# Interleaving gates and branches, and leaving six weight units unsplit, on the long cores of a hybrid decoder layer

**Profiler page.** The page is one execution under the profiler, slowest core; times in us unless marked ns, Lnnn a source line. Parts: engine busy times, 40 slices in busy tenths (PEclk is TensorE's granted clock), DMA queues, the critical chain, the costliest instruction groups (busy, mean ns, idle before and its releaser), DMA issues.

```text
span 505.1 us, 6830 instructions; the slowest of 8 cores (478.4 to 505.1 us)
## 1 busy us (share of the span) xinstructions
PE 479.3 (95%) x2780; PEld 421.0 (83%) x2780; DVE 305.9 (61%) x502; ACT 217.7 (43%) x276; POOL 12.2 (2%) x14
## 2 busy tenths in 40 slices
PE   5899999989999999999999999979997999999994
PEld 4899999977888988888888988758875899999983
DVE  2346965879985471732431697888994274444462
ACT  2237866771111302403011687777760453333331
POOL 0000000000000000000000000000322000000000
PEclk9999999989999999999999999989997999999998
DMA  8999800053000400080000799997996667899941
GB/s 238 325 372 314 306 1 0 1 183 151 0 1 0 158 10 1 8 325 1 0 2 0 259 418 419 363 358 284 395 370 249 245 221 302 342 293 354 328 137 47
DMA packets 18196, 98.26 MB, mean 195 GB/s; under 512 B 1860, under 2 KB 5836, under 8 KB 7280
## 3 DMA queue, kind: packets, MB, share of 16 engines
q1 hardware_dynamic: 18160, 97.77, 53.8%
HBM read 96.12 MB, written 1.64 MB: 194 GB/s over the span
## 4 chain that ended last, share of the span: by engine, by line
PE 68%; DVE 16%; ACT 7%; issue 3%; DMA 2%; POOL 2%; SPq 0%; DVEq 0%; ACTq 0%; POOLq 0%
PE ps L688 20%; PE ps L694 13%; PE ps L695 13%; PE ps L696 13%; DVE w_more_rest_late L1492 2%; DMA w_raw<-in_wts 2%; DVE w_rest L1492 2%; DVE w_lo_late L1492 2%; POOL va_late L1479 2%; ACT wh_late L1116 2%; PE ps L804 1%; DVE dec_late L1492 1%; PE ps L962 1%; PE ps L949 1%; PE ps L937 1%
## 5 line engine op out<-in xcount | busy, mean ns | idle before, releaser
L694 PE MATMUL ps<-w_hi_late,xh_hi_late 128*128 128x512 f32 x168 | 68.2, 406 | 1.4 <-DVE w_lo_late L1492 1.4
L1492 DVE TENSOR_TENSOR w_more_rest_late<-w_more_late,wh_late 128x2048 fp32r<-128x2048 f32 x25 | 57.8, 2321 | 15.1 <-ACT wh_late L1116 15.0
L696 PE MATMUL ps<-w_hi_late,xh_lo_late 128*128 128x512 f32 x168 | 66.2, 394 | 0.0
L695 PE MATMUL ps<-w_lo_late,xh_hi_late 128*128 128x512 f32 x168 | 66.0, 393 | 0.0
L1492 DVE TENSOR_TENSOR w_rest<-w_raw,wh_late 128x2048 fp32r<-128x2048 f32 x23 | 52.8, 2310 | 13.2 <-ACT wh_late L1116 13.2
L688 PE MATMUL ps<-xo,w_raw 128*128 128x128 f32 (+2 forms) x512 | 59.7, 278 | 0.0
L688 PEld LDWEIGHTS ps<-xo,w_raw 128*128 128x128 f32 x512 | 59.3, 191 | 0.3 <-issue 0.2
L1116 ACT ACTIVATE wh_late<-w_more_late 128x2048 fp32r<-128x2048 f32 x25 | 47.3, 1909 | 2.9 <-PE ps L696 2.5
L1116 ACT ACTIVATE wh_late<-w_raw 128x2048 fp32r<-128x2048 f32 x23 | 43.8, 1912 | 4.6 <-PE ps L696 3.5
L694 PEld LDWEIGHTS ps<-w_hi_late,xh_hi_late 128*128 128x128 f32 x168 | 32.0, 190 | 8.2 <-issue 2.2
L696 PEld LDWEIGHTS ps<-w_hi_late,xh_lo_late 128*128 128x128 f32 x168 | 31.9, 190 | 7.0
(11 more groups left out here) (324 smaller groups left out, 845.5 us busy)
## 6 DMA issues: line engine op xcount, KB each, us to landing
w_raw<-in_wts SPq DMA_DIRECT2D x50, 1024.0 KB, 8.8
w_more_late<-in_wts SPq DMA_DIRECT2D x35, 1024.0 KB, 9.1
xh_raw_late<-in_x_hist SPq DMA_DIRECT2D x4, 896.0 KB, 11.3
w_raw<-in_wts SPq DMA_DIRECT2D x4, 256.0 KB, 5.6
xo<-in_x_own SPq DMA_DIRECT2D x2, 350.0 KB, 4.7
x_late<-in_x_tok SPq DMA_DIRECT2D x1, 512.0 KB, 7.2
g_fin_late<-in_g_fin SPq DMA_DIRECT2D x1, 512.0 KB, 8.3
out_y_t<-hm_late SPq DMA_DIRECT2D x2, 256.0 KB
```

The lines of the kernel that those rows point to most:

```text
L694: pe.matmul(out, lh, rh, start=first, stop=False)
L695: pe.matmul(out, lh, rl, start=False, stop=False)
L696: return pe.matmul(out, ll, rh, start=False, stop=last)
L1492: return dve.tensor_tensor(out, x, y, op)
```

**Timings so far.**

| | us |
|---|---|
| time, median of 3 runs (lowest, highest) | 508.35 (507.87, 508.43) |
| the profiled execution's own time | 506.86 |
| its span, on core 5, the slowest | 505.1 |
| spans of the odd cores 1, 3, 5, 7 | 502.3, 504.4, 505.1, 502.0 |
| spans of the even cores 0, 2, 4, 6 | 478.4, 478.6, 479.5, 482.8 |
| core 5: TensorE / VectorE / ScalarE / GpSimd busy | 479.3 / 305.9 / 217.7 / 12.2 |
| core 5, 285 to 295 us: DMA share, GB/s | 1.01, 403 |
| core 5, 365 to 375 us: DMA share, GB/s | 1.01, 379 |

**Task.**

```python
proj = h @ w_in            # 1024 -> 10760: ..., ga, ..., ob, ..., gates (4 x 1024)
o_a = head_rms_norm(o_a, norm_hgrn) * silu(ga)
o_b = sigmoid(ob) * head_rms_norm(h_b, norm_mlstm)
proj_br = einsum('btnc,ncd->btnd', branches, w_branch)      # 4 x (512 -> 1024)
gate = sigmoid(gates.reshape(bt, t, 4, 1024))
merged = sum(gate * proj_br, axis=2)
out = merged @ w_out
x = x + out
x = x + square(relu(rms_norm(x) @ w_up)) @ w_down
```

**Change tried.** The tail's items go branch by branch and half by half: two gate units, then the branch unit that they gate. The sums over branches become `merge` items on VectorE, and GpSimd has none left. Six units (two of ga, four of the gates of the first branch, number 2) are no longer split: `plain` makes one float32 product for each k block from the unsplit tokens and the raw weights. Rounded weights get a fifth slot, `wh_more`, up to the MLP; `gS` shrinks from eight tiles to a ring of four.

```diff
@@ -47,9 +47,9 @@
 SLOTS = 4
 EXTRA = 5
 BR_ORDER = (2, 3, 0, 1)
-BR_JOBS = tuple((n, half) for half in range(2) for n in BR_ORDER)
 UP_AHEAD = 4
 WIDE_SLOTS = 4
+PLAIN = (("ga",), ("gt", 2, 0), ("gt", 2, 1))
 
 
 PAR = {}
@@ -121,31 +121,37 @@
 
 def wide_tail(units, items):
 
-    keys = [(("ga",), 2), (("ob",), 2)] + [(("gt", n, half), 2) for n in BR_ORDER for half in range(2)]
-    keys += [(("br", n, half), 1) for n, half in BR_JOBS]
-    parts = [(key, i, n) for key, n in keys for i in range(n)]
+    parts = [((name,), i, 2) for name in ("ga", "ob") for i in range(2)]
+    for n in BR_ORDER:
+        for half in range(2):
+            parts += [(("gt", n, half), 0, 2), (("gt", n, half), 1, 2), (("br", n, half), 0, 1)]
     parts += [(("out", half), i, 2) for i in range(2) for half in range(2)]
     c, d, a, b = BR_ORDER
     after = {(("ga",), 0): [("l_score",)], (("ob",), 0): [("l_state_b",)], (("gt", c, 0), 0): [("l_out_b",)],
-             (("gt", c, 1), 1): [("l_norm",)], (("gt", d, 0), 1): [("l_turn", 0)], (("gt", d, 1), 1): [("l_turn", 1)],
-             (("br", d, 1), 0): [("turn_m", 0)], (("out", 0), 0): [("turn_m", 1)],
+             (("gt", c, 1), 0): [("l_norm",)], (("br", c, 1), 0): [("l_turn", 0)], (("gt", d, 0), 1): [("l_turn", 1)],
+             (("gt", b, 1), 1): [("turn_m", 0)], (("out", 0), 0): [("turn_m", 1)],
              (("out", 1), 1): [("turn_x", 0), ("turn_x", 1)]}
     first = len(units) + 2
-
-    def split(n):
-        if n < len(parts):
-            items.append(("split_w", first + n))
+    splits = [("split_w", first + n) for n, (key, i, count) in enumerate(parts) if key not in PLAIN]
+
+    def split():
+        items.extend(splits[0:1])
+        del splits[0:1]
 
     for p in range(2):
-        split(p)
+        split()
         units.append(("qb", p))
         items.append(("unit", len(units) - 1))
-    split(2)
     for n, (key, i, count) in enumerate(parts):
-        split(n + 3)
+        if key not in PLAIN or n < 2:
+            split()
         units.append((key[0] + "_w",) + key[1:] + (i,))
-        items.append(("wide", key, i, count, first + n))
+        items.append(("plain" if key in PLAIN else "wide", key, i, count, first + n))
         items.extend(after.get((key, i), []))
+        if n and parts[n - 1][0][0] == "br" and parts[n - 1][0][1] != c and parts[n - 1][0] != ("br", b, 1):
+            items.append(("merge",) + parts[n - 1][0][1:])
+        if key == ("br", b, 1):
+            items.append(("merge", b, 1))
     base = len(units)
     order = [("up", 0), ("up", 1), ("down_w", 0), ("down_w", 1)]
     order += [(name, j) for j in range(2, FF // 256) for name in ("up", "down_w")]
@@ -323,8 +329,8 @@
 
     def job_of(it):
 
-        if it[0] == "wide":
-            return it[0:2]
+        if it[0] in ("wide", "plain"):
+            return "wide", it[1]
         if it[0] in ("up_a", "up_b"):
             return "unit", UNIT_AT["up", it[1]]
         if it[0] == "tile_a":
@@ -337,6 +343,15 @@
     SIDE = {it: n for n, it in enumerate([it for it in ITEMS if it[0] in SIDE_KINDS])}
     WIDE = {u: n for n, u in enumerate([it[1] for it in ITEMS if it[0] == "split_w"])}
     WIDE_LAST = {it[1]: WIDE[it[4]] for it in ITEMS if it[0] == "wide"}
+    plain = [it for it in ITEMS if it[0] == "plain"]
+    PLAIN_AT = {it[4]: n for n, it in enumerate(plain)}
+    PLAIN_LAST = {it[1]: n for n, it in enumerate(plain)}
+    ATTENTION = len([u for u in WIDE if UNITS[u][0] != "down_w"])
+    WIDE_SLOT = [n % (WIDE_SLOTS + 1) if n < ATTENTION else (n - ATTENTION) % WIDE_SLOTS for n in range(len(WIDE))]
+    WIDE_BEFORE = [max([m for m in range(n) if WIDE_SLOT[m] == WIDE_SLOT[n]], default=None) for n in range(len(WIDE))]
+    GATE = {it[1]: n for n, it in enumerate([it for it in ITEMS if it[0] in ("wide", "plain") and it[1][0] == "gt"
+                                             and it[2] == 0])}
+    GATES = list(GATE)
     HIST_LAST = [DONE["fa_hist", FT - 1, PARTS - 1]] + [DONE["tile", x, NH - 1] for x in ("ia", "kb", "vb")]
     if not ns:
         HIST_LAST[1] = DONE["own_tile", "ia"]
@@ -493,7 +508,8 @@
                     hm = sb(mlp, "hm", [P, KT, T])
                     u_hi, u_lo = [sb(mlp, n, [P, 4, 2, T], F32R) for n in ("u_hi", "u_lo")]
                     ur, u_t = [sb(mlp, n, [P, 2, 2, T]) for n in ("ur", "u_t")]
-                gS = sb(st, "gS", [P, 4, 2, 512])
+                gS = sb(st, "gS", [P, 4, 512])
+                wh_more = sb(st, "wh_more", [P, UNIT], F32R)
                 c_end = sb(st, "c_end", [P, H, P + 2])
                 with ExitStack() as mlp:
                     m_hi, m_lo = [sb(mlp, n, [P, KT, P], F32R) for n in ("m_hi", "m_lo")]
@@ -539,7 +555,11 @@
             return raw(u).rearrange("p (k n) -> p k n", k=nk)
 
         def wide_halves(u, nk):
-            return [x.rearrange("p (k n) -> p k n", k=nk) for x in (wh[:, WIDE[u] % WIDE_SLOTS, :], rest_of(u))]
+            return [x.rearrange("p (k n) -> p k n", k=nk) for x in (rounded(WIDE[u]), rest_of(u))]
+
+        def rounded(n):
+
+            return wh[:, WIDE_SLOT[n], :] if WIDE_SLOT[n] < WIDE_SLOTS else wh_more[:, :]
 
         def rest_of(u):
 
@@ -548,7 +568,9 @@
 
         def wait_job(eng, it):
 
-            if it[0] == "wide":
+            if it[0] == "wide" and it[1] in PLAIN_LAST:
+                eng.wait_ge(sem("plain_done"), PLAIN_LAST[it[1]] + 1)
+            elif it[0] == "wide":
                 eng.wait_ge(sem("wide_done"), WIDE_LAST[it[1]] + 1)
             else:
                 eng.wait_ge(sem("job_done"), DONE[it] + 1)
@@ -586,6 +608,8 @@
                     sp.wait_ge(sem("down_k_done"), UNITS[w][1] + 1)
                 elif w in WIDE:
                     sp.wait_ge(sem("wide_done"), WIDE[w] + 1)
+                elif w in PLAIN_AT:
+                    sp.wait_ge(sem("plain_done"), PLAIN_AT[w] + 1)
                 elif w is not None:
 
                     if unit_job(w) is not None:
@@ -765,6 +789,18 @@
                                  i == 0 and k == 0, i == count - 1 and k == 3)
                 mm.then_inc(sem("wide_done"), 1)
 
+            def plain(it):
+                _, key, i, count, u = it
+                job = job_of(it)
+                wait_unit(u)
+                if i == 0:
+                    wait_bank(job)
+                w = raw_k(u, 4)
+                for k in range(4):
+                    mm = pe.matmul(bank(JOB[job]), ho[:, 4 * i + k, 0:P], w[:, k, :], start=i == 0 and k == 0,
+                                   stop=i == count - 1 and k == 3)
+                mm.then_inc(sem("plain_done"), 1)
+
             def down_w(it):
                 _, j, u, halves = it
                 n = WIDE[u]
@@ -789,6 +825,8 @@
                     unit(it)
                 elif kind == "wide":
                     wide(it)
+                elif kind == "plain":
+                    plain(it)
                 elif kind == "down_w":
                     down_w(it)
                 elif kind in ("up_a", "up_b"):
@@ -858,7 +896,7 @@
                     pe.wait_ge(sem("o_tok"), it[1] + 1)
                     side_done(it, turn_heads((gaS, obS)[it[1]]))
                 elif kind == "turn_m":
-                    pe.wait_ge(sem("merged_all"), it[1] + 1)
+                    pe.wait_ge(sem("merged"), 5 + it[1])
                     side_done(it, turn_heads(merged[:, it[1] * 512:(it[1] + 1) * 512].rearrange("p (k n) -> p k n", n=P)))
                 elif kind == "turn_x":
                     pe.wait_ge(sem("x1_made"), it[1] + 1)
@@ -1180,7 +1218,7 @@
 
             def wide(it):
                 _, key, i, count, u = it
-                job = it[0:2]
+                job = job_of(it)
                 if i < count - 1 or key[0] in ("br", "out"):
                     return
                 wait_job(act, job)
@@ -1191,7 +1229,10 @@
                 elif key[0] == "ob":
                     evac(job, act.activation(obS[:, :, :], src.rearrange("p (h n) -> p h n", h=H), ACT.Sigmoid))
                 else:
-                    evac(job, act.activation(gS[:, key[1], key[2], :], src, ACT.Sigmoid))
+                    n = GATE[key]
+                    if n >= 4:
+                        wait_evac(act, ("wide", ("br",) + GATES[n - 4][1:]))
+                    evac(job, act.activation(gS[:, n % 4, :], src, ACT.Sigmoid))
 
             def square_sum(v, n):
                 if n >= 2:
@@ -1205,7 +1246,7 @@
                     unit(it)
                 elif kind == "up_b":
                     unit(job_of(it))
-                elif kind == "wide":
+                elif kind in ("wide", "plain"):
                     wide(it)
                 elif kind == "split_w":
                     u = it[1]
@@ -1213,9 +1254,9 @@
                     if n == 0:
                         wait_hist_over(act)
                     act.wait_ge(sem(f"w_in{PLACE[u]}"), 16 * LOADS[u])
-                    if n >= WIDE_SLOTS:
```

(50 more changed lines are left out.)

**Estimate beforehand.** TensorE was taken to bound the odd cores' tail, with two bubbles where VectorE feeds it late. Savings of 5.6, 6 and 3 us sum to 14.6, less 1.6 for new waits: 13 us, giving 495.3 us (490.5 to 501).

**Effect.** The edit cost 1.2% of the run time.

| | before | after |
|---|---|---|
| time, median, us | 508.34 | 514.0 (511.9 to 515.95, 4 runs) |
| ratio, 95% interval | | 1.0116 (1.0091 to 1.0142) |
| span of the profiled run, slowest core | 505.1 (core 5) | 510.0 (core 1) |
| spans of the even cores | 478.4 to 482.8 | 481.7 to 485.2 |
| first TensorE instruction of the last qb units to the first of the MLP, slowest core | 279.6 to 396.0 = 116.4 | 280.1 to 401.0 = 120.8 |

The account below looks back on a forecast made before the run.

Parts of the forecast that it names:

- the slot's deeper lead: Tail: the fifth slot for rounded weights, with six subtractions spared VectorE, wins 3 of 4.9 us of waits and half clock.
- an allowance of 1.6 us: Tail: taken off the 14.6 us of savings for new waits, as VectorE and weight arrival are near TensorE's pace.
- a way to 512 us: After the unsplit units VectorE or weights fall behind; a third of 22 units at half clock, 17 us more; slower: 0.04.
- The unsplit units: Six tail units, 24 k blocks on TensorE: each block falls from 0.68 to 0.45 us, 5.6 us less.
- The bubble at the transposes for w_out: Ahead of w_out: TensorE's 4.3 us wait for VectorE's last sum plus 3.4 us half clock; 6 of 7.7 us back.
- VectorE's load: Tail: three units, a product and a sum take VectorE 7.9 us against TensorE's 8.2 us, close to full.
- The early waits for split weights: Tail: TensorE's waits of 3.3 us and about 1.6 us of half clock; 3 of 4.9 us saved.

**Why the prediction was wrong.**

The forecast was 13 us less, 495.3 us, and the kernel took 5.7 us more, 514.0 us (ratio 1.0116, interval 1.0091 to 1.0142).

**Main cause of the slower time: roundings placed ahead of weights that had not landed.** The list of items gave every rounding four roundings' lead. With six units left unsplit, four roundings reach over up to eight units, beyond the weights that have arrived. ScalarE and VectorE work their queues in order, so they stood at those roundings with urgent small work behind: ScalarE waited 20.8 us for weights where it had waited 0.4 us, ga's sigmoid ran 12 us after its products, and TensorE waited 3.1 and 4.5 us for two pieces of mLSTM work on VectorE, with half clock behind the second. With the roundings alone put back in step with the units, nothing else altered, ScalarE's wait was 0.8 us, both of TensorE's waits were gone, and the ratio to the kernel before was 0.9987 (0.9971 to 1.0004) instead of 1.0116: 6.5 us, the whole loss. This step was missing from the forecast: it counted what the unsplit units spare VectorE and the slot's deeper lead as pure gain, and named new waits only as an allowance of 1.6 us. "TensorE: Matmul & The Clock Gate" of the Trainium skill says in its section "Architectural detail: the array is 16× 32×32, not 1× 128×128" that the queues of ScalarE and VectorE are strictly first in, first out; this trace agrees, with the sigmoid at 307.64 us behind roundings at 296.73 and 304.41 us that had each waited for DMA.

The forecast also named a way to 512 us, with a chance of 0.04 for any slower time: VectorE or the weights fall behind the unsplit units, and restarts at half clock cost 17 us. That number came near, its mechanism did not: the weights were late for roundings placed too early, not for TensorE, and the half clock behind the stalls cost 1.7 us.

**The unsplit units: wrong in sign.** The forecast took the 64 float32 instructions of two units of before, 7.15 us, for 64 matmuls and scaled 0.112 us for 128 columns to 0.45 us for 512. The code issues 32 there, 16 per unit; each float32 matmul shows as two instructions, so the right figure was 0.22 us and the estimate 0.89. Measured: 0.86 us per k block, 3.44 us per unit, against 2.8 us split. Instead of 5.6 us less, TensorE had 4.0 us more work. Where all was split and the roundings stood in step, the ratio was 0.9993, hardly different from 0.9987 with six units unsplit. The six units spare VectorE six subtractions of 2.3 us, and TensorE's waits in the tail were 6.0 us with them unsplit and 8.9 us with all split, with 6 and 12 products at half clock; that makes up for the 4.0 us. "FP8 and Floating Point Precision" of the Trainium skill says in "TensorE Precision Notes" that true float32 takes four passes through the array. With one float32r product of 0.23 us taken for one pass, an unsplit block would take 0.92 us, an estimate; the trace has 0.86 us, a little less, and it agrees that an unsplit block is dearer than three products.

**The bubble at the transposes for w_out: right in its place, and a new one beside it.** Forecast were 6 us back out of 4.3 us of wait and 3.4 us of half clock. The half clock was misread: it lasted 12 products and cost 2.4 us. At its place, the transposes of the second half's sum, 0.7 us of wait was left, so 6.0 us came back. That this equals the forecast is partly luck, as 2.4 of them were priced at 3.4. The forecast left out the transposes of the first half's sum: there 2.4 us of wait were new, which leaves 3.7 us. Once the early stalls were removed, that new wait was 3.9 us. With all units split it was 3.8 us, and TensorE's following unit ran at half clock, at a ratio of 0.9993. The change had swapped a GpSimd sum of 3.2 us beside VectorE's queue for a sum within it.

**VectorE's load: named, and judged too lightly.** The forecast had 7.9 of 8.2 us per three units and took it for enough. The traces have 7.8 of 8.3 us. It is enough only without a backlog. With all units split VectorE ran without a gap from 341 us on. Its first product for the second branch started 8.8 us after its matmuls had ended, and the fourth behind it, the last but one of all, still 5.8 us late. Placing each sum ahead of the next subtraction brought that wait from 3.8 to 1.6 us, but a new one of 1.6 us stood behind it, and the ratio was 0.9987. Leaving out seven eighths of the columns of three branches' products and sums, 0.9 us less per three units, brought the lag from 8.8 to 2.1 us over the same five products, took the wait away and gave 0.9890 (0.9861 to 0.9919), 1.0% or some 5 us less than with all columns. So VectorE's load costs the interleaved kernel that much. Two things are not shown: what the interleaving is worth by itself, as no run keeps the sums on GpSimd, and what the kernel before would gain from the same omission.

**The early waits for split weights, 4.9 us with their half clock: gone,** where 3 us had been forecast, but the larger stalls took their place in the same stretch. The unsplit units were hardly needed for it: with all units split one such wait of 0.8 us was left. In that kernel, however, the transposes of the HGRN2 and mLSTM outputs wait 2.1 and 1.4 us for VectorE, against 0.4 us in the kernel before; what causes this is not traced.

Sum for the slowest core: 4.0 more for the unsplit units, 7.6 for the two stalls, about 1.7 for the half clock behind them, less 3.7 and 4.9, makes 4.7 us; measured from qb to the MLP were 4.4. The sum compares core 5 before with core 1 after, and each core has its own stalls and half clock (core 1: 113.7 to 120.8 us, core 5: 116.4 to 118.8). The range, 490.5 to 501, left out the true time because the terms were each taken as savings in one direction.

**What to carry to other kernels.**

Count a software pipeline's lead in what it waits for (here weight units and their loads), not in its own steps: when some units skip the step, the same lead in steps reaches loads that have not landed, and an in-order engine holds all its small work behind them. Before scaling a duration from the profile, divide the group's time by the number of calls in the code, and measure a group up to where the next instructions keep their usual distance, not up to the next start. An engine that has 7.8 of every 8.3 us taken works off a backlog by half a microsecond per period, so moving another engine's work into it, or an entry up in its queue, can give back what it seems to win.

**What the runs showed of the hardware.**

- A float32 matmul of 128 rows by 512 columns took two instructions and 0.86 us; three float32r products of the same block took 0.69 us. Float32 by 128 columns took 0.22 us, so the wide form was a little cheaper per column, 1.68 against 1.75 ns.
- Small bubbles can cost twice: behind the wait of 4.46 us the next 16 small matmul instructions took 3.46 us at 1.2 GHz, against 1.8 us. Behind the wait of 3.1 us, and behind waits of 1.6 us, the clock stayed at 2.4 GHz. In the kernel before, a wait of 1.9 us was followed by half clock on core 5 and not on core 1.
- A load of 1 MB issued while several others were under way landed after 13.48 us; from 295 to 305 us of that stretch the core's DMA moved 423 GB/s.
